# FFN gate product of tiles 2 to 21 as seven quarter products, in a two-layer streaming encoder

### What does this kernel compute?

```python
def swiglu(h, w_gate, w_up, w_down):
    return (jax.nn.silu(h @ w_gate) * (h @ w_up)) @ w_down

for l in range(DEPTH):                       # DEPTH = 2
    x = x + 0.5 * swiglu(rms_norm(x, norm_ffn1[l]), ffn1_w_gate[l], ffn1_w_up[l], ffn1_w_down[l])
    ...
    x = x + 0.5 * swiglu(rms_norm(x, norm_ffn2[l]), ffn2_w_gate[l], ffn2_w_up[l], ffn2_w_down[l])
```

### What does the change do?

Tiles 0 and 1 of the gate product, the whole up product and the down product stay as they are. The other 20 gate tiles of each FFN go in five units of four tiles. With the gate weights of a unit as a 2 x 2 block matrix (two tile pairs by two halves of the channels) and the activations as another (two halves of the channels by two halves of the frames), Strassen's scheme in Winograd's form takes seven block products in place of eight. Each is 24 matmuls of 256 columns. DVE makes the four weight sums of a unit (128 x 1024) and, at the start of a stage, four activation sums T1 to T4 from the products of x and the gain; ACT rounds them, DVE makes their low parts. DVE adds the products out of PSUM, with ACT's copy of the first. The gate's weight blocks are loaded to buffers of their own, outside the ring; ring positions of POOL's splits follow the order of use. A unit has 11 ring chunks (7 + 4) where it had 8. The splits of the FFN's activations for the down product move into the last unit. The hardware loops over turns and chunks are written out. In the first layer the store of the padded bias rows to DRAM is issued later.

```diff
+HALF = S // 2
+FIRST = 2
+UNITS = (KF - FIRST) // 4
+PARTS = 7
+RING_A11, RING_S2, RING_A12, RING_S1, RING_S3, RING_S4, RING_A22 = range(PARTS)
+T1, T2, T3, T4 = range(4)
+GATE_BANKS = (0, 1, 2, 6, 0, 1, 2)
+UP_BANKS = ((4, 5), (3, 7))
...
+                for unit in range(UNITS):
+                    j = 1 + 2 * unit
+                    if unit:
+                        sp.wait_ge(lo_made, lows[0] - 4)
+                    else:
+                        sp.wait_ge(chunk_begun, AHEAD + ring_at(l, f) + (2 if behind_first else 1))
+                    held(1, w_a21[:, :], j + 1, 0)
+                    held(2, w_a22[:, :], j + 1, 1)
+                    held(0, w_a11[:, :], j, 0)
+                    held(3, w_a12, j, 1)
+                    lows[0] += PARTS
+                    for n in (j, j + 1):
+                        for a, b in G8:
+                            load(u_[:, bass.ds(l * KD + a, b - a), n * PAIR:(n + 1) * PAIR], (b - a, PAIR))
...
+            ring, place = [0], [0]
+            def lo(src):
+                s = ring[0] % SLOTS
+                ring[0] += 1
+                pool.wait_ge(hi_made, ring[0])
+                nc.gpsimd.tensor_tensor(wlo[:, s, :], src, whi[:, s, :].bitcast(F32), ALU.subtract
                                         ).then_inc(lo_made, 1)
+            def plain(n):
+                for _ in range(n):
+                    lo(raw[:, place[0] % SLOTS, :])
+                    place[0] += 1
+            def ffn():
+                plain(4)
+                for unit in range(UNITS):
+                    lo(w_a11[:, :])
+                    lo(w_s2[:, :])
+                    lo(w_a12)
+                    lo(w_s1[:, :])
+                    lo(w_a21[:, :])
+                    lo(w_s2[:, :])
+                    lo(w_a22[:, :])
+                    plain(4)
+                plain((KD // 2) * len(G22))
             for l in range(DEPTH):
...
+                ffn()
...
-                ring(ahead)
+                ring(ahead - 1)
+                for j in (T3, T2, T1, T4):
+                    act.wait_ge(t_made, C.next(t_made))
+                    nc.scalar.activation(t_hi[:, j, :, :], tf[:, j, :, :], ACT.Copy).then_inc(t_high, C.made(t_high))
                 rstd_from(4)
                 if first:
                     first()
...
+                sums = C.now(sum_made)
+                rounded_held(0, w_a11[:, :])
+                rounded_sum(sums, 2, w_s2[:, :])
+                rounded_held(3, w_a12)
+                def silu(tiles, toks):
+                    nc.scalar.activation(gates4[:, tiles, toks], gates4[:, tiles, toks], ACT.Silu
+                                         ).then_inc(silu_made, C.made(silu_made))
+                def act_high(n):
+                    for _ in range(n):
+                        hi_of(act_hi[:, turned_to[0], :], act_raw[:, turned_to[0], :])
+                        turned_to[0] += 1
+                turned_to = [0]
+                for unit in range(UNITS):
+                    last = unit == UNITS - 1
+                    rounded_sum(sums, 1, w_s1[:, :])
+                    act.wait_ge(product, C.next(product))
+                    nc.scalar.activation(s1, ps[:, GATE_BANKS[0], :], ACT.Copy
+                                         ).then_inc(bank_read[GATE_BANKS[0]], C.made(bank_read[GATE_BANKS[0]]))
...
+                    rounded_sum(sums, 3, w_a21[:, :])
+                    rounded_sum(sums, 4, w_s2[:, :])
+                    act.wait_ge(gate_scaled, C.next(gate_scaled))
+                    silu(slice(0, 2), slice(0, HALF))
+                    rounded_held(2, w_a22[:, :])
+                    ring()
+                    act.wait_ge(gate_scaled, C.next(gate_scaled))
+                    silu(slice(2, 4), slice(HALF, S))
+                    ring()
+                    act.wait_ge(gate_scaled, C.next(gate_scaled))
+                    silu(slice(0, 2), slice(HALF, S))
+                    ring()
+                    act.wait_ge(gate_scaled, C.next(gate_scaled))
+                    silu(slice(2, 4), slice(0, HALF))
+                    ring()
...
+                    if not last:
+                        rounded_held(0, w_a11[:, :])
+                        rounded_sum(sums, 2, w_s2[:, :])
+                        rounded_held(3, w_a12)
+                act.wait_ge(product, C.now(product))
+                act_high(6)
+                ring()
+                act_high(6)
+                ring()
+                act_high(8)
+                ring()
+                act_high(2)
                 if behind:
...
+            def tees(gain):
+                for t in range(KD):
+                    nc.vector.tensor_scalar(hx[:, t, :], x[:, t, :], gain(t), None, ALU.mult
+                                            ).then_inc(t_step, C.made(t_step))
+                dve.wait_ge(t_step, C.now(t_step))
...
+                nc.vector.tensor_tensor(tf[:, T3, :, :], b22, b12, ALU.subtract).then_inc(t_made, C.made(t_made))
+                dve.wait_ge(t_made, C.now(t_made))
+                nc.vector.tensor_tensor(tf[:, T2, :, :], tf[:, T3, :, :], b11, ALU.add
+                                        ).then_inc(t_made, C.made(t_made))
+                nc.vector.tensor_tensor(tf[:, T1, :, :], b12, b11, ALU.subtract).then_inc(t_made, C.made(t_made))
+                dve.wait_ge(t_made, C.now(t_made))
+                nc.vector.tensor_tensor(tf[:, T4, :, :], b21, tf[:, T2, :, :], ALU.subtract
+                                        ).then_inc(t_made, C.made(t_made))
+                t_low(T2, 2)
+            def t_low(j, made):
+                dve.wait_ge(t_high, C.now(t_high) + made)
+                nc.vector.tensor_tensor(t_lo[:, j, :, :], tf[:, j, :, :], t_hi[:, j, :, :].bitcast(F32), ALU.subtract
+                                        ).then_inc(t_split, C.made(t_split))
...
+                def sums_held(unit):
+                    for n in (1, 2, 0):
+                        dve.wait_ge(held_loaded[n], C.next(held_loaded[n], 16))
+                    nc.vector.tensor_tensor(w_s1[:, :], w_a21[:, :], w_a22[:, :], ALU.add
+                                            ).then_inc(sum_made, C.made(sum_made))
+                    dve.wait_ge(sum_made, C.now(sum_made))
+                    nc.vector.tensor_tensor(w_s2[:, :], w_s1[:, :], w_a11[:, :], ALU.subtract
+                                            ).then_inc(sum_made, C.made(sum_made))
+                def third_sum():
+                    nc.vector.tensor_tensor(w_a21[:, :], w_a11[:, :], w_a21[:, :], ALU.subtract
+                                            ).then_inc(sum_made, C.made(sum_made))
...
+                base = ring_at(l, f) + 4
+                for m in range(2):
+                    dve.wait_ge(for_dve, C.next(for_dve))
+                    nc.vector.tensor_tensor(gates4[:, m, :], ps[:, m, :], rstd, ALU.mult
+                                            ).then_inc(bank_read[m], C.made(bank_read[m]))
+                t_low(T1, 3)
+                sums_held(0)
+                t_low(T3, 1)
+                third_sum()
+                t_low(T4, 4)
...
+                for unit in range(UNITS):
+                    last = unit == UNITS - 1
+                    dve.wait_ge(held_loaded[3], C.next(held_loaded[3], 16))
+                    dve.wait_ge(lo_made, SLOTS + base + RING_S2 + 1)
+                    nc.vector.tensor_tensor(w_s2[:, :], w_a12, w_s2[:, :], ALU.subtract
+                                            ).then_inc(sum_made, C.made(sum_made))
+                    p1, p6, p2, p5, p7, p3, p4 = GATE_BANKS
+                    def added(dst, b, other):
+                        return nc.vector.tensor_tensor(halved(dst) if dst is u2 or dst is u4 else dst,
+                                                       halved(ps[:, b, :]), halved(other), ALU.add)
+                    def scaled(tiles, toks):
+                        nc.vector.tensor_tensor(gates4[:, tiles, toks], gates4[:, tiles, toks],
+                                                square[:, 0:1, toks].to_broadcast([P, 2, HALF]), ALU.mult
+                                                ).then_inc(gate_scaled, C.made(gate_scaled))
+                    left, right = slice(0, HALF), slice(HALF, S)
+                    first, second = slice(0, 2), slice(2, 4)
+                    C.step(product)
+                    dve.wait_ge(product, C.next(product))
+                    dve.wait_ge(bank_read[p1], C.next(bank_read[p1]))
+                    added(u2, p6, s1).then_inc(bank_read[p6], C.made(bank_read[p6]))
+                    dve.wait_ge(product, C.next(product))
+                    dve.wait_ge(to_split, C.now(to_split))
+                    added(gates4[:, first, left], p2, s1).then_inc(bank_read[p2], C.made(bank_read[p2]))
+                    dve.wait_ge(bank_read[p2], C.now(bank_read[p2]))
+                    scaled(first, left)
...
+                    dve.wait_ge(product, C.next(product))
```

(130 more changed lines are left out.)

124 lines of the change are left out of this document (79 added, 45 removed).

### What does the profiler show before the change?

One profiled execution on the slowest core, in us unless ns is written; L12 is line 12 of the kernel. 1 busy time (PEld: TensorE's weight loads), 2 busy tenths in 40 slices (PEclk: granted clock), 3 DMA queues, 4 the chain that ended last, 5 costly groups with the idle time before them and its releaser, 6 DMA issues.

```text
span 2617.1 us, 31979 instructions
## 1 busy us (share of the span) xinstructions
PE 2602.7 (99%) x11804; PEld 2118.9 (81%) x11804; DVE 893.4 (34%) x1585; ACT 1117.8 (43%) x1635; POOL 1131.0 (43%) x478
## 2 busy tenths in 40 slices
PE   9999999999999999999999999999999999999999
PEld 7888887878877788888888888878888778888887
DVE  4223136751345332221132231458423453322210
ACT  5333235843546443332243332467445464433321
POOL 5444444455432344444444444444544324444443
PEclk9999999999999999999999999999999999999999
DMA  5333624423323223332333322243233222333322
GB/s 163 96 96 98 221 88 120 108 89 105 108 64 99 86 91 98 96 98 96 97 103 96 96 93 97 88 127 102 85 109 100 71 91 89 98 96 97 99 89 77
DMA packets 258614, 263.01 MB, mean 100 GB/s; under 512 B 9574, under 2 KB 243174, under 8 KB 258518
## 3 DMA queue, kind: packets, MB, share of 16 engines
q1 hardware_dynamic: 253178, 251.65, 31.2%
q10 hardware_dynamic: 5340, 10.02, 1.2%
HBM read 252.25 MB, written 10.57 MB: 100 GB/s over the span
## 4 chain that ended last, share of the span: by engine, by line
PE 95%; DVE 3%; ACT 1%; DMA 1%; issue 0%; SPq 0%; ACTq 0%; POOL 0%; DVEq 0%; POOLq 0%
PE ps L1382 29%; PE ps L1386 29%; PE ps L1387 29%; PE ps L1622 1%; PE ps L1680 1%; PE ps L1695 1%; PE ps L1640 1%; PE ps L1644 1%; PE ps L1645 1%; DVE scan L1195 1%; DVE scan L1187 1%; DVE u_parts L1160 0%; DVE scan L1192 0%; PE ps L1565 0%; PE ps L1569 0%; PE ps L1570 0%
## 5 line engine op out<-in xcount | busy, mean ns | idle before, releaser
L547 POOL TENSOR_TENSOR wlo<-raw,whi 128x1024 fp32r<-128x1024 f32 x466 | 1129.6, 2428 | 1464.7 <-ACT whi L571 1464.5
L1382 PE MATMUL ps<-h_lo,whi 128*128 128x512 f32 x2272 | 887.5, 391 | 4.8 <-DVE y L1127 4.6
L1387 PE MATMUL ps<-h_hi,wlo 128*128 128x512 f32 x2272 | 885.2, 390 | 0.0
L1386 PE MATMUL ps<-h_hi,whi 128*128 128x512 f32 x2272 | 885.1, 390 | 0.0
L571 ACT ACTIVATE whi<-raw 128x1024 fp32r<-128x1024 f32 x466 | 489.1, 1054 | 733.8 <-PE ps L1382 697.6
L1382 PEld LDWEIGHTS ps<-h_lo,whi 128*128 128x128 f32 x2272 | 427.2, 188 | 99.7 <-issue 10.6
L1387 PEld LDWEIGHTS ps<-h_hi,wlo 128*128 128x128 f32 x2272 | 427.0, 188 | 89.0
L1386 PEld LDWEIGHTS ps<-h_hi,whi 128*128 128x128 f32 x2272 | 427.2, 188 | 88.1
L1382 PE MATMUL ps<-act_lo,whi 128*128 128x512 f32 x704 | 274.0, 389 | 0.0
L1387 PE MATMUL ps<-act_hi,wlo 128*128 128x512 f32 x704 | 273.9, 389 | 0.0
L1386 PE MATMUL ps<-act_hi,whi 128*128 128x512 f32 x704 | 273.9, 389 | 0.0
(11 more groups left out here) (192 smaller groups left out, 2571.0 us busy)
## 6 DMA issues: line engine op xcount, KB each, us to landing
raw<-in_w_in SPq DMA_DIRECT2D x124, 512.0 KB
raw<-in_w_gate SPq DMA_DIRECT2D x88, 512.0 KB
raw<-in_w_up SPq DMA_DIRECT2D x88, 512.0 KB
raw<-in_w_down SPq DMA_DIRECT2D x80, 512.0 KB
rel_band<-rel_rows ACTq DMA_DIRECT2D x1, 8192.0 KB, 39.4
raw<-in_w_up_b SPq DMA_DIRECT2D x16, 512.0 KB
raw<-in_w_out SPq DMA_DIRECT2D x16, 512.0 KB
raw<-in_w_up_a SPq DMA_DIRECT2D x16, 384.0 KB
```

What stands on the lines that cost most here:

```text
L547: nc.gpsimd.tensor_tensor(wlo[:, s, :], raw[:, s, :], whi[:, s, :].bitcast(F32), ALU.subtract).then_inc(lo_made, 1)
L1382: ins = pe.matmul(ps[:, b, :], w_hi, x_lo, start=start, stop=False)
L1386: pe.matmul(ps[:, b, :], w_hi, x_hi, start=False, stop=False)
L1387: return pe.matmul(ps[:, b, :], w_lo, x_hi, start=False, stop=stop)
```

### How fast was the old version?

| | before |
|---|---|
| time, median of 3 runs | 2618.78 us (2617.11 to 2621.09) |
| span of the profiled execution | 2617.1 us |
| PE (matmuls) busy | 2602.7 us, 99% |
| PEld (weight loads) busy | 2118.9 us, 81% |
| DVE busy | 893.4 us, 34% |
| ACT busy | 1117.8 us, 43% |
| POOL busy | 1131.0 us, 43% |
| DMA | 100 GB/s over the span |

### What happened to the run time?

Slower: a run takes 0.73% more time than it did.

With the change the kernel takes 2638.03 us (median of 4 runs, 2637.37 to 2638.27), beside 2618.62 us before (4 runs): a ratio of 1.0073, 95% interval 1.0059 to 1.0087. It became 19.4 us slower, where 24 us less were forecast. The profiled execution took 2636.2 us, 19.1 us more than the one of before.

The account below looks back on a forecast made before the run. TensorE, busy 99% of the span, was taken to set the time: 2618.8 us, less 40 for cheaper gate units, plus 16 for stalls (4 inside units, 12 at stage starts), gave 2595 us, range 2570 to 2632.

Parts of the forecast that it names:

- The price of a 256-column matmul: Gate units on TensorE: 0.118 us per matmul with its load, 168 taking 19.8 us against 21.8, 40 us less over 20 units.
- The way to slower that the forecast named: Half-width matmuls not under 0.13 us, load and column stream not fully overlapping: nothing won, stalls make 2635 us; slower: 0.20.
- No stall inside a unit: POOL's 2.42 us split keeps up with a 2.8 us quarter product; stalls inside units about 0.2 us, 4 us in all.
- The opening, 3 us a stage: Start of each feed-forward stage: fifth chunk rounded behind the SiLU, next chunk awaiting two DVE sums; 12 us in four stages.
- more where POOL runs: Stage start: DVE's two sums of 1024 columns take about 1.4 us each, longer beside POOL, by no stated amount.
- the work ahead of the inverse RMS: Extra roundings, sums and evictions on ACT and DVE, far from full, were to fit beside TensorE; no time added.

### Why was the prediction wrong?

**The main cause.** The seven-product units win 32 us, and the openings of the four feed-forward stages lose 50 us. At a stage's start the inverse RMS, the gate's scaling and SiLU, the sums of activations and the sums and splits of the first unit's weights all fall together on DVE, POOL and ACT, and TensorE, which had never waited there, stands still 3.4 to 11.4 us and then runs through the first unit in 26.7 instead of 20.15 us. Two runs carry this. With POOL's seven splits of each first unit cut to 8 columns the kernel took 2608.4 us instead of 2638.0. With the first unit of each stage multiplied plainly, the fifth chunk rounded ahead of the inverse RMS and the activation sums rounded behind the SiLUs it took 2601.6 us, beside 2619.1 us before, with the scheme on 16 of 20 units.

**The price of a 256-column matmul: nearly right.** The forecast took 0.118 us, from half a 512-column matmul and from a transpose with its load. The trace has 0.120 us, so a unit wins 1.6 us and not 2.0, 32 us and not 40. The way to slower that the forecast named, 0.13 us or more, did not come; that its 2635 us lies near the measured time is chance. The Trainium skill ("TensorE: Matmul & The Clock Gate", section "LDWEIGHTS (loading the stationary operand)") puts a load at columns/1.2 ns, by which one of 128 columns is an estimated 107 ns. The trace lies above it at 120 ns, so such a load as the floor is not contradicted, and no run here tells it from the 256 columns, which by half of a 512-column matmul are 113 ns.

**No stall inside a unit: right for 16 of 20.** POOL is busy 13.8 and DVE 12.7 of 20.1 us there. With that slack the two take turns, and TensorE never waits for it.

**The opening, 3 us a stage: the step that failed.** It was forecast as one late rounding and two sums of 1.4 us each, 12 us in all; it cost 50 us, 24 in gaps ahead of the first units and 26 inside them. Three things were missing.

First, DVE and POOL were counted as engines that run beside each other, with a vague "more where POOL runs": in truth each instruction of the one can wait for a whole instruction of the other. The second and the fourth weight sum took 3.3 and 3.4 us instead of 1.2, the low part of the last activation sum 3.4 instead of 1.2, POOL's splits up to 3.4 instead of 2.4. From the first weight sum to the end of the fourth DVE took 19.0 us, and 9.5 us for the same instructions with POOL's splits cut to 8 columns. So the sixth and seventh product came late as well. With POOL's splits cut, the first units lost 5.6 us in all instead of 26; with DVE's sums of the first unit and its low parts of three activation sums cut to 8 columns they lost 9 us, and the kernel took 2620.9 us.

Second, only the fifth chunk and its successor were followed, while DVE's whole list up to the fourth sum (low parts, up tiles, gating) lies ahead of the sixth product.

Third, the work ahead of the inverse RMS was held to be free, because DVE and ACT are idle most of the time on the mean. In the last stage the gap is 3.4 us: 1.9 us of it is the late rounding, which was counted with 1.7 us, and 1.5 us comes from ACT reading the RMS sum that much later, behind the roundings of the activation sums T1 to T4 and a table load. The first stage was counted like the others. There the RMS sum stands 12 matmuls ahead of the opening's end instead of 24, DVE reaches the activation sums later, ACT reads the RMS sum 6.9 us later than before, and the gap is 11.4 us. With the first unit plain, moving the fifth chunk's rounding ahead of the inverse RMS gave 17.5 us (13.9 of gaps, 3.0 of clock), and moving the roundings and low parts of T1 to T4 behind it 8.3 us more.

**The clock.** It halves in or behind the gaps (granted 0.50 in both the last 5.3 us of the first stage's gap and the product behind it), and that looks like a cause: the second product starts 5.6 us behind the first instead of 2.9. With TensorE kept busy in the gaps by matmuls that nothing reads the clock stayed up and the kernel took 2638.1 us, the same, since the second product's split came no earlier. Where the next operands came in time it did cost: with DVE's sums left out, the same added matmuls gave 7.8 us (2620.9 to 2613.0 us), and with the first unit plain the slow clock behind the four gaps took 7.7 us.

What was not settled: how the 26 us inside the first units divide between POOL's own time, DVE's own time and their turns, as taking out either one's share removes most of it; and whether all 20 units could be had with a mended opening, since the fastest run has the first unit of each stage plain.

### What carries over to other kernels?

Price a change that loads the side engines at its worst moment, not at its mean: here DVE was busy 34% and POOL 43% of the time and looked free, and at the openings both were full. Where DVE instructions with two SBUF inputs stand beside POOL instructions, add their times as on one engine. When a scheme needs preparation, let the first piece of work run without it, and keep whatever the next stage's first wait hangs on ahead of the preparation in each engine's order.

### What did the runs show of the hardware?

- A DVE copy of 128 x 8 elements took 2.30 us while POOL subtracted, 0.17 us otherwise, while DVE instructions of 128 x 512 with one input in PSUM kept their 0.68 us throughout. The length of a DVE instruction is no measure of what POOL costs it.
- Float32r matmuls of 256 columns, each with its own weight load, run at 0.120 us, 53% of the 0.227 us of 512 columns: the price of halving the columns is 6%.
- A gap of 3.4 us on TensorE was followed by a mean granted clock of 0.70 over the next 5.6 us, at one opening with a gap of 3.75 us by 0.50 over the whole first product. It cost nothing where the next operand was late anyway, and 2.4 us behind a gap of 5.3 us where it was not.
